# Mixed block: attention scores of two heads together, the inversion's start in two halves, weight remainders inside its levels

**Trace summary.** One profiled execution on the slowest core, in us unless ns is written; L12 is line 12 of the kernel. 1 busy time (PEld: TensorE's weight loads), 2 busy tenths in 40 slices (PEclk: granted clock), 3 DMA queues, 4 the chain that ended last, 5 costly groups with the idle time before them and its releaser, 6 DMA issues.

```text
span 1506.2 us, 18653 instructions
## 1 busy us (share of the span) xinstructions
PE 1465.9 (97%) x6999; PEld 1203.7 (80%) x6999; DVE 811.5 (54%) x811; ACT 675.4 (45%) x774; POOL 113.1 (8%) x105
## 2 busy tenths in 40 slices
PE   8999999899999999999999999999999988999998
PEld 7888887678888888888887788888877786688887
DVE  4545565655545555445444446555466754465454
ACT  5444455555444444444544434444456542254442
POOL 0000023430000000000001200000010710000000
PEclk9999999999999999999999999999999999899999
DMA  7655754335655566556645355556664101255552
GB/s 253 223 179 183 251 168 151 121 112 196 195 183 186 174 199 192 191 185 209 218 149 193 112 188 177 186 189 195 196 219 141 57 1 57 84 178 185 183 189 76
DMA packets 157768, 253.18 MB, mean 168 GB/s; under 512 B 9825, under 2 KB 101649, under 8 KB 157457
## 3 DMA queue, kind: packets, MB, share of 16 engines
q1 hardware_dynamic: 154736, 247.21, 50.3%
q10 hardware_dynamic: 2976, 5.20, 1.0%
HBM read 251.33 MB, written 1.05 MB: 168 GB/s over the span
## 4 chain that ended last, share of the span: by engine, by line
PE 89%; DVE 4%; ACT 3%; issue 2%; DMA 1%; POOL 0%; ACTq 0%; SPq 0%; DVEq 0%; POOLq 0%
PE bank L1749 26%; PE bank L1751 26%; PE bank L1750 26%; ACT w_hi L566 2%; DVE w_lo L1193 2%; PE bank L1816 1%; PE bank L1761 1%; PE bank L2317 1%; DMA x<-in_x 1%; PE bank L2329 0%; ACT hid L575 0%; PE bank L1854 0%; PE bank L2328 0%; PE bank L2223 0%; PE bank L2224 0%
## 5 line engine op out<-in xcount | busy, mean ns | idle before, releaser
L1193 DVE TENSOR_TENSOR w_lo<-raw,w_hi 128x2048 fp32r<-128x2048 f32 x226 | 517.1, 2293 | 361.8 <-ACT w_hi L566 361.4
L1749 PE MATMUL bank<-w_hi,xT_hi 128*128 128x512 f32 x1356 | 542.8, 400 | 6.4 <-DVE w_lo L1193 3.2
L566 ACT ACTIVATE w_hi<-raw 128x2048 fp32r<-128x2048 f32 x229 | 436.4, 1912 | 217.0 <-PE bank L1751 211.8
L1751 PE MATMUL bank<-w_hi,xT_lo 128*128 128x512 f32 x1356 | 530.2, 391 | 0.0
L1750 PE MATMUL bank<-w_lo,xT_hi 128*128 128x512 f32 x1356 | 529.5, 390 | 0.0
L1749 PEld LDWEIGHTS bank<-w_hi,xT_hi 128*128 128x128 f32 x1356 | 255.7, 189 | 59.6 <-DVE w_lo L1193 4.3
L1751 PEld LDWEIGHTS bank<-w_hi,xT_lo 128*128 128x128 f32 x1356 | 255.3, 188 | 54.8
L1750 PEld LDWEIGHTS bank<-w_lo,xT_hi 128*128 128x128 f32 x1356 | 256.0, 189 | 50.4 <-issue 0.7
L1751 PE MATMUL bank<-w_hi,hT_lo 128*128 128x512 f32 x484 | 188.6, 390 | 0.0
L1749 PE MATMUL bank<-w_hi,hT_hi 128*128 128x512 f32 x480 | 187.6, 391 | 1.0 <-DVE hT_lo L1206 1.0
L1750 PE MATMUL bank<-w_lo,hT_hi 128*128 128x512 f32 x480 | 186.8, 389 | 0.0
(11 more groups left out here) (291 smaller groups left out, 941.0 us busy)
## 6 DMA issues: line engine op xcount, KB each, us to landing
raw<-in_ffn_w_in SPq DMA_DIRECT2D x174, 512.0 KB, 4.7
raw<-in_ffn_w_out SPq DMA_DIRECT2D x88, 512.0 KB, 4.1
raw<-in_w_ff SPq DMA_DIRECT2D x64, 512.0 KB, 4.3
raw<-in_rt_w_in SPq DMA_DIRECT2D x48, 512.0 KB, 4.6
raw<-in_w_in SPq DMA_DIRECT2D x28, 512.0 KB, 4.7
raw<-in_da_w_in SPq DMA_DIRECT2D x24, 512.0 KB, 4.6
raw<-in_rt_w_out SPq DMA_DIRECT2D x16, 512.0 KB, 4.1
raw<-in_da_w_out SPq DMA_DIRECT2D x8, 512.0 KB, 4.3
```

The costliest lines, as they stand in the source:

```text
L566: act.activation(w_hi[:, n % RING, :], raw[:, n % RING, :], ACT.Copy).then_inc(hi_ready, 1)
L1193: dve.tensor_tensor(w_lo[:, n % RING, :], raw[:, n % RING, :], w_hi[:, n % RING, :].bitcast(F32), ALU.subtract).then_inc(lo_ready, 1)
L1749: pe.matmul(dst, lT_hi, r_hi, start=start, stop=False)
L1751: return pe.matmul(dst, lT_lo, r_hi, start=False, stop=stop)
```

**Old kernel.**

- time, median of 3 runs: 1507.88 us (1506.51 to 1507.95)
- profiled execution: time, span: 1507.99 us, 1506.2 us
- granted TensorE clock, mean of the span: 0.992
- busy: PE, PEld, DVE, ACT, POOL: 97%, 80%, 54%, 45%, 8%
- last chain of waits: PE, DVE, ACT, issue: 89%, 4%, 3%, 2%
- DMA: 253.18 MB, mean 168 GB/s

**Task.**

```python
def second_block(x, ...):
    u = rms_norm(h, mix_norm_gain[layer])
    proj = u @ w_in[layer]
    ...
    o_att = chunked_rel_attention(aq, ak, av, ...)     # 8 heads of 64, chunks of 64 tokens
    ...
    o_dn = gated_delta_rule(dq, dk, dv, log_decay, beta)   # 4 heads of 128
    o_dn = rms_norm(o_dn, dn_out_gain[layer]) * jax.nn.silu(dgate)
    mixed = jnp.concatenate([o_att, o_dn], axis=-1) @ w_out[layer]
    h = h + mixed
    ...

def chunked_rel_attention(...):
    scores = jnp.einsum('bcqhd,bckhd->bchqk', qc, kb) * (Dh ** -0.5) + bias[None, None]
    p = jax.nn.softmax(scores, axis=-1)
    o = jnp.einsum('bchqk,bckhd->bcqhd', p, vb)

def gated_delta_rule(q, k, v, g, beta):
    a_strict = jnp.where(strict, jnp.einsum('bhnid,bhnjd->bhnij', k_beta, k) * l_mask, 0.0)
    t_mat = a_strict + jnp.eye(CHUNK)
    value = triangular_solve(t_mat, v_beta, ...)
    k_cumdecay = triangular_solve(t_mat, k_beta * jnp.exp(decay)[..., None], ...)
    attn_intra = jnp.where(tril, jnp.einsum('bhnid,bhnjd->bhnij', q, k) * l_mask, 0.0)
    ...
    def step(S, inp):                # once for each of the 4 chunks, in order
        v_new = val - kc @ S
        o = qd @ S + att @ v_new
        S = S * cd + kt^T @ v_new
```

**Patch.**

- The scores of heads 2p and 2p + 1 are issued together (`pair_scores`): their 64-row products alternate between the two halves of the rows, and then come the 128-row products with the bias, with three calls a head where there were five with the bias and the products mixed. The pairs stand ahead of the Gram products and in levels 1, 3 and 5.
- At the start of the inversion each half of four units has its own semaphore count. VectorE takes the first two heads' maxima first, and forms the masked intra-chunk products (`dn_attT`) after the first masks. `dn_MT` gets a buffer of its own.
- The remainders of blocks n1, n1 + 1 and n1 + 2 are formed in levels 2, 3 and 5, and `att_out(0)` in level 4.
- In `recur` the products with the state of all four heads stand ahead of those within the chunk.
- VectorE forms the remainder of the turned attention output ahead of the reductions of the other half.
- Three groups of operations of GpSimd wait for the masks of later levels.

```diff
@@ -185,7 +185,6 @@
 
         dn_XT = by_pair(flat(conv_v))
         dn_LT = by_pair(xg[:, 0, :])
-        dn_MT = dn_LT
         dn_exprow = by_pair(xg[:, 1, :])
         dn_Y = by_pair(flat(dn_khT))
         dn_val = dn_AT
@@ -193,6 +192,7 @@
         dn_state, dn_vnew = [xg[:, 0, 0:512], flat(kT[:, 4:6, :])], xg[:, 0, 512:1024]
         dn_y = room[:, 0:1024].rearrange("p (t n) -> p t n", t=2)
         sq8 = by_pair(square)
+        dn_MT = sq8
         att_y = mx_att[:, 0, :, :]
         out_gain = gains[:, 0, 0:512]
         conv_row = gains[0:CONV_K * 12, 0, 512:640]
@@ -1150,12 +1150,14 @@
                 pool.tensor_tensor(dn_kbe, dn_tok[1], wide(bed), ALU.mult).then_inc(mx_ktail, 1)
                 pool.wait_ge(mx_ktail, 1)
                 pool.tensor_tensor(dn_ktail, dn_tok[1], wide(etail), ALU.mult).then_inc(mx_ktail, 1)
-                pool.wait_ge(mx_gram, 2)
+                pool.wait_ge(mx_MT, 4)
                 pool.tensor_tensor(dn_qhT[:, :, 0:P], dn_qhT[:, :, 0:P], quarter(dn_exprow, 0), ALU.mult)\
                     .then_inc(mx_ktail, 1)
+                pool.wait_ge(mx_MT, 6)
                 pool.tensor_tensor(dn_qhT[:, :, P:T], dn_qhT[:, :, P:T], quarter(dn_exprow, 1), ALU.mult)\
                     .then_inc(mx_qd, 1)
                 pool.wait_ge(proj_read, 6 + 2 * 25)
+                pool.wait_ge(mx_MT, 8)
                 for t in range(2):
                     pool.tensor_tensor(by_four(mx_gate[:, t, :]), by_four(mx_gate[:, t, :]),
                                        dn_gain[:, :].unsqueeze(1).to_broadcast([P, 4, P]), ALU.mult)\
@@ -1186,6 +1188,12 @@
                 chain[0] += 1
                 ins.then_inc(dve_chain, 1)
                 dve.wait_ge(dve_chain, chain[0])
+
+            def mark(ins):
+
+                chain[0] += 1
+                ins.then_inc(dve_chain, 1)
+                return chain[0]
 
             def split(n, turns=0):
 
@@ -1642,36 +1650,40 @@
                     dve.tensor_scalar(flat(kT[:, 2 * c:2 * c + 2, :]), bank[3 - 2 * c][:, :], att_gain[:, 1:2], None,
                                       ALU.mult).then_inc(mx_ak, 1)
 
+                maxima(0)
+                maxima(1)
                 dve.wait_ge(mx_masked, 2)
-                dve.wait_ge(mx_gram, 1)
+                gram = []
                 for b in range(2):
-                    last = dve.tensor_tensor(flat(quarter(dn_AT, b)), flat(quarter(dn_AT, b)), bank[4 + b][:, :], ALU.mult)
-                link(last)
-
-                dve.tensor_tensor(dn_X, dn_AT, level[0], ALU.mult).then_inc(mx_N0, 1)
-                dve.wait_ge(mx_N0, 1)
+                    dve.wait_ge(mx_gram, b + 1)
+                    gram.append(mark(dve.tensor_tensor(flat(quarter(dn_AT, b)), flat(quarter(dn_AT, b)), bank[4 + b][:, :],
+                                                       ALU.mult)))
                 for b in range(2):
-                    last = dve.tensor_tensor(quarter(dn_XT, b), two_idents, quarter(dn_X, b), ALU.subtract)
-                link(last)
-                dve.wait_ge(mx_gram, 2)
+                    dve.wait_ge(dve_chain, gram[b])
+                    dve.tensor_tensor(quarter(dn_X, b), quarter(dn_AT, b), level[0][:, 4 * b:4 * b + 4, :], ALU.mult)\
+                        .then_inc(mx_N0, 1)
+                first_XT = []
                 for b in range(2):
+                    dve.wait_ge(mx_N0, b + 1)
+                    first_XT.append(mark(dve.tensor_tensor(quarter(dn_XT, b), two_idents, quarter(dn_X, b), ALU.subtract)))
+                for b in range(2):
+                    dve.wait_ge(mx_N0T, b + 1)
+                    dve.wait_ge(dve_chain, first_XT[b])
+                    dve.tensor_tensor(quarter(dn_X, b), two_idents, by_four(bank[4 + b][:, :]), ALU.subtract)\
+                        .then_inc(mx_inv0, 1)
+                    level_mask(1, b)
+                for b in range(2):
+                    dve.wait_ge(mx_gram, 3 + b)
                     dve.tensor_tensor(flat(quarter(dn_attT, b)), flat(quarter(dn_LT, b)), bank[6 + b][:, :], ALU.mult)\
                         .then_inc(mx_attT, 1)
-                maxima(0)
-                dve.wait_ge(mx_N0T, 1)
-                for b in range(2):
-                    dve.tensor_tensor(quarter(dn_X, b), two_idents, by_four(bank[4 + b][:, :]), ALU.subtract)\
-                        .then_inc(mx_inv0, 1)
-                dve.wait_ge(mx_attT, 2)
-                for b in range(2):
-                    level_mask(1, b)
-                maxima(1)
                 for n in range(1, LEVELS):
                     if n + 1 < LEVELS:
                         for b in range(2):
                             level_mask(n + 1, b)
-                    if n == 5:
+                    if n == 4:
                         att_out(0)
+                    elif n > 1:
+                        split(n1 + min(n - 2, 2))
                     for b in range(2):
                         dve.wait_ge(mx_Z, 2 * (n - 1) + b + 1)
                         if n > 1:
@@ -1681,17 +1693,15 @@
                                 .then_inc(mx_inv, 1)
                         if b == 0:
                             maxima(n + 1)
+                maxima(7)
 
                 dve.wait_ge(mx_val, 1)
                 dve.wait_ge(mx_inv, 4 * (LEVELS - 2) + 2)
                 for b in range(2):
                     dve.tensor_copy(flat(quarter(dn_kcT, b)), bank[6 + b][:, :]).then_inc(mx_valsb, 1)
                 recur(0)
-                maxima(7)
-                split(n1)
                 recur(1)
                 att_out(1)
-                split(n1 + 1)
                 recur(2)
                 dve.wait_ge(mx_aor, 1)
                 dve.wait_ge(mx_ao, 4)
@@ -1700,19 +1710,18 @@
                                              ALU.mult, ALU.mult).then_inc(mx_ay, 1)
                 recur(3)
 
+                def turned_output(p, b):
+                    for t in range(2):
+                        dve.wait_ge(yT_hi, 8 + 2 * p + t + 1)
+                        at = (slice(None), slice(4 * p, 4 * p + 4), slice(t * P, t * P + P))
+                        dve.tensor_tensor(xT_lo[at], by_four(bank[b + t][:, :]), xT_hi[at].bitcast(F32), ALU.subtract)\
+                            .then_inc(yT_lo, 1)
+
+                turned_output(0, 0)
                 for t in range(2):
                     dve.wait_ge(mx_osq, t + 1)
                     dve.tensor_reduce(dn_ss[:, 0, 4 * t:4 * t + 4], by_four(square[:, t * 512:t * 512 + 512]), AX_X,
                                       ALU.add).then_inc(mx_oss, 1)
-
-                def turned_output(p, b):
-                    for t in range(2):
-                        dve.wait_ge(yT_hi, 8 + 2 * p + t + 1)
-                        at = (slice(None), slice(4 * p, 4 * p + 4), slice(t * P, t * P + P))
-                        dve.tensor_tensor(xT_lo[at], by_four(bank[b + t][:, :]), xT_hi[at].bitcast(F32), ALU.subtract)\
-                            .then_inc(yT_lo, 1)
-
-                turned_output(0, 0)
                 dve.wait_ge(mx_or, 1)
                 dve.wait_ge(mx_gate_gain, 2)
                 for t in range(2):
@@ -1720,7 +1729,6 @@
                                       ALU.mult).then_inc(mx_y, 1)
                     dve.wait_ge(mx_y, 2 * t + 1)
                     dve.tensor_tensor(dn_y[:, t, :], dn_y[:, t, :], mx_gate[:, t, :], ALU.mult).then_inc(mx_y, 1)
-                split(n1 + 2)
                 turned_output(1, 6)
                 split(n1 + 3)
                 split(n1 + 4)
@@ -2167,17 +2175,19 @@
                                                   mx_att[:, s, t, at:at + P], ident)
                         tr.then_inc(mx_aT_psum, 1)
 
-                def scores(i):
-
-                    if i >= 2:
-                        pe.wait_ge(mx_P, 2 * (i - 1))
-                    r = slice(i % 2 * AT_DH, (i % 2 + 1) * AT_DH)
-                    q, k, S = qT[r, i // 2, :], kT[r, i // 2, :], bank[i % 2]
-                    pe.matmul(S[:, 0:P], q[:, 0:P], k[:, 0:P], start=True, stop=False)
-                    pe.matmul(S[:, 0:P], bias[:, i, 0:P], flip, start=False, stop=True)
-                    pe.matmul(S[:, P:384], q[:, P:T], k, start=True, stop=False)
-                    pe.matmul(S[:, P:T], bias[:, i, P:T], flip, start=False, stop=False)
-                    pe.matmul(S[:, T:384], bias[:, i, 0:P], flip, start=False, stop=True).then_inc(mx_S, 1)
+                def pair_scores(p):
+
+                    if p:
+                        pe.wait_ge(mx_P, 4 * p)
+                    rows = [slice(m * AT_DH, (m + 1) * AT_DH) for m in range(2)]
+                    for m in range(2):
+                        pe.matmul(bank[m][:, 0:P], qT[rows[m], p, 0:P], kT[rows[m], p, 0:P], start=True, stop=False)
+                    for m in range(2):
+                        pe.matmul(bank[m][:, P:384], qT[rows[m], p, P:T], kT[rows[m], p, :], start=False, stop=False)
+                    for m in range(2):
```

(48 more changed lines are left out.)

**Predicted.** TensorE and a chain through VectorE were taken to set the end in turns, no weight transfer; 4.4 + 3 + 1.6 + 1 - 1 + 1.9 + 1.5 + 2 + 2 = 16.4 us saved gave 1491.5 us, range 1485.5 to 1497.5.

**Outcome.** The edit saved 1.4% of the run time.

| | before | after |
|---|---|---|
| time, median of 4 executions | 1507.2 us (1506.49 to 1507.95) | 1487.48 us (1481.84, 1482.49, 1492.47, 1494.35) |
| ratio | | 0.9858, 95% interval 0.983 to 0.9885 |
| profiled execution: time, span | 1507.99 us, 1506.2 us | 1481.84 us, 1480.0 us |
| mean granted clock, profiled execution | 0.992 | 1.000 |

The account below looks back on a forecast made before the run.

Parts of the forecast that it names:

- The start: Inversion ahead of level 1: two overlapping half chains and GpSimd moved away put level 1 near 1206, 4.4 us saved.
- The scores: Scores in the levels: a pair takes 2.4 to 3.0 us instead of 4.0, 3 us; last head's scores leave, 1.6 us.
- The levels: Levels 2 and 4: attention output in level 4 instead of 5 gives about 1 us; remainder in level 2 costs 1 us.
- The recurrence: Behind the levels: moved remainder gives 1.9 us, grouped output products 1.5 us, output turned ahead of the reductions 2 us.
- grouped products: Recurrence steps: grouping the output products gives 0.7 us a step, counted as 1.5 us.
- the earlier turned output: Ahead of the output projection: turning the output before the reductions starts the projection sooner than 1293.25; 2 us should last.
- The clock behind the third step: Recurrence: third step runs at 0.50 clock over 9 us; a shorter wait may keep the clock, 2 of possible 5 us.
- a way to a slower kernel: Thinner TensorE work halves the clock for about two levels, 8.4 us each, ending near 1516 us; chance of slower 0.03.

**Why the prediction came out right in direction and range, and where its terms were off.**

The prediction was 1491.5 us, 16.4 us less, in a range of 1485.5 to 1497.5; measured were 1487.48 us, 19.7 us less. The shorter two of the four executions, 1481.84 and 1482.49 us, lie below the range.

The median itself is luck in part: with two executions in each group it lies between them, where no execution was. Had the clock held in three of the four, it would have been near 1482 us, below the range.

**The main cause.** 16.8 us of work and waits were taken off TensorE's path, and a smaller, unsteady part came from the clock. With products that nothing reads put into TensorE's waits, so that the clock stays up, the kernel before takes 1498.56 us and the kernel after 1481.76. The profiles place 16.4 of them: 5.1 up to level 1, 4.0 in the levels and 8.1 from the products of the inverse to the projection, less 0.7 behind it. The kernel before loses some 9 us to half clock (1507.62 without these products, 1498.56 with them). The kernel after loses between nothing and 12.6 us: with them 1481.2 to 1482.7 in five executions, without them 1481.8, 1482.5, 1492.5 and 1494.4. At the medians this leaves some 3 us of the gain to the clock (9.1 less 5.7).

**The start** (predicted: level 1 at 1206 instead of 1210.24, counted as 4.4 us though these two give 4.2, by a chain in two overlapping halves and GpSimd out of the way). Right, by 5.1 us: level 1 began 8.61 us after the first scores instead of 13.70. The two subtractions that had taken 3.31 us beside GpSimd took 1.29. The Trainium skill ("SBUF — State Buffer", "SBUF: two separate sides") says that a VectorE operation with two SBUF inputs and a GpSimd operation that reads SBUF lock one port pair against each other for a whole instruction; the trace agrees, since the 3.31 us come back when GpSimd is put back beside them.

**Missed at the start: the clock.** No term stood for level 1. In the kernel before it had run at 0.61 of the clock over 6 us and took 10.63 us; now it took 8.81, although it holds the scores of two heads instead of one. With the start in one part again and GpSimd beside it, the kernel lost 10.0 us and not 5: 5.4 until level 1 and 4.2 in it, at a clock of 0.50.

**The scores** (predicted: 2.4 to 3.0 us a pair instead of 4.0, counted as 3 us over three pairs, and 1.6 us more for the last head behind the levels). The sum came out, 5.0 us against 4.6, by two errors that cancel. A pair takes 2.26 us, less than the low end. But the last head is one of the six in the three pairs, so its 1.6 us are counted twice. By the rows, five heads in the levels took 10.05 us and three pairs take 6.78, which is 3.3 us; behind the levels the last head's leaving gave 1.7: 1.0 at its own place and not 2.01, because its scores had covered a wait that is now open for 0.97 us, and 0.7 because the second step no longer waits for its exponentials. With the heads of a pair one after the other again, everywhere, the kernel is 7.9 us slower over four pairs; this is the price of that order, with two single heads in 4.2 us, and not the gain over the kernel before, where one head stood in a wait of TensorE's.

The low end of the pair was missed because I did not count on the two heads' 64-row products running together: in the chain of waits both heads' first products take 0.42 us, where one head's took 0.41. The Trainium skill ("TensorEngine Tiling (Array Packing)", "Key Properties") says both that a change of tiling mode drains TensorE and that different tiles work in parallel. The trace agrees: a call of 128 columns takes 0.22 us among its like and 0.42 where the rows change. By the rows the 64-row products of a pair take 0.85 us, where their 768 columns at 0.22 us per 128 would be 1.34 one after the other; so most of the 2 us a pair are the changes of rows, two where there were eight. The two parts were not tried apart.

**The levels** (predicted: 1 us from the attention output in level 4, 1 us lost to the remainder in level 2). The first was met: in the kernel before TensorE waited 1.15 us for it in level 5, and there is no such wait after. The loss was 0.7 us: level 2 took 6.90 us where level 4, without a remainder, took 6.36, and 0.1 us followed in level 3.

**The recurrence** (predicted: 1.9 us from the remainder, 1.5 from grouped products, 2 from the earlier turned output, and the 1.6 of the last head: 7.0 us). At full clock the stretch from the products of the inverse to the projection fell from 33.71 us, with the waits filled, to 25.26 in the profile after: 8.4 us. The rows give 1.7 for the last head's scores; 1.9 for the remainder; and 2.0 for the grouped products, which save 0.9 us a step, 2.89 us of alternating calls against 2.03, but only 0.3 in the third step, where the wait for the attention output is now open for 0.5 us. The 0.7 us a step that was predicted would be 2.1 over three steps, and not the 1.5 counted. The projection had waited 2.73 us and now didn't; the gated half was late by 0.53 us afterwards, so the predicted 2 us are met. The grouped products and the earlier turned output were not tried alone, so their shares are read from the rows.

**The clock behind the third step** (predicted: 2 us of a possible 5). This is the term that was mis-sized, and in a way that one number can't mend. With only the remainders moved, the stretch to the projection took 6.3 us less in the kernel before: 1.9 us are the wait and 4.4 the clock, which stayed at 1.00 until the projection, and 1.3 were lost again there. But with all the edits the clock falls in some executions and not in others. No profile caught the longer group of the kernel after; the fall was seen in the kernel with the heads of a pair one after the other, from the second step of the recurrence to the projection, and it goes with the filled waits. The prediction named this risk only as a way to a slower kernel, in the levels. At the medians it took back 5.7 of the 9.1 us. What makes it likelier is not shown: with only the remainders moved, one execution of ten was 9 us longer as well.

With the remainders alone put back into the recurrence the kernel after took 1486.68 us, and each of the four executions lost 3 to 6 us against 1482 with a clock of 0.992 to 0.998. Why none of them had the full 11 us loss stays open.

**What to carry to other kernels.**

Where the profile shows half clock, price the work at both levels and ask which wait stands ahead of it; then count the clock as a term of its own, with an outcome for "it stays" and one for "it falls", and look whether executions fall into two groups before you trust a median of few. Before you count work as taken off the path, look whether it stood in a wait. A few products that nothing reads, put into TensorE's waits, are a cheap test of that term and may be a cure: they gave some 9 us here to a kernel from which nothing was taken. Issue products that use half of the rows for two heads in turn, without full-row products between them; it saved 2 of 4.2 us a pair here, together with one call less a head.

**What the runs showed of the hardware.**

- The clock fell to half in a stretch where no wait of TensorE was longer than 1 us. In the kernel with the heads of a pair one after the other the granted clock was 1.00 over 1252 to 1258 us (TensorE busy 5.03 of 6 us) and 0.50 to 0.51 for the 30 us that followed, although its matmuls showed as busy for 9.22 of every 10 us. Half clock stretches the same products, 1.02 to 1.90 us for eight, and so makes a thin stretch look full: here 9.22 of 10 us went with half clock, and 7.94 of 10 us in the kernel after with full clock.
- The same instructions kept full clock in one execution and lost it in another: the stretch from the products of the inverse to the projection took 25.26 us in the profile after and 36.23 in that of the kernel with the heads one after the other, whose program is the same there. The Trainium skill ("TensorE: Matmul & The Clock Gate", "What's actually happening") says that the gate watches TensorE's activity in a window that runs free of the kernel, so that the moment of a change depends on where in the window the work falls; this would explain two groups. The runs here show the groups, and that with filled waits only the shorter one came up, but not the window.
- Where the waits were filled, the mean clock was 0.998 to 1.000 in all ten executions, of the kernel before and after alike; beside them the kernel before had 0.985 to 0.992.
